# Modulation products on column groups, convolution read from PSUM, half of the one-hots on ScalarE

## The diff under test

- **Modulation products.** A piece's eight products go to four groups of 32 columns of the array by turns (`tile_position`), so each group accumulates two products into its own partitions (0, 32, 64, 96) of the bank. DVE then has four linked adds in place of one. `stage_mod` does the same with plain fp32 weights: no split on ACT and DVE, eight products of 128x512 for each chunk, four linked adds. Its SP list begins with the weights; bias and small table come after the second chunk and the two large tables after the fourth.
- **Convolution.** DVE reads the banks itself. The centre tap is one product over 384 tokens; each of the other six taps is two multiply-adds, one for the context tokens and one for the latent ones, cut at the edges, so that no zero columns are needed. The copies on ACT, the buffer and its memset are gone. The DVE loop is written out. PE's first z chunk waits until chunks 0 to 4 are convolved, its second for two blocks more, and the narrow product for all.
- **One-hots.** Of the eight gated tiles of a group, DVE makes four as before. ACT makes the other four: `Abs(position - key)`, then `Relu(gate - gate * distance)`, with negated keys and gates made once ahead. ACT makes those of group g + 1 ahead of the copies of group g. PE waits for two semaphores in place of one.

```diff
@@ pe_mod
             for k in range(KT):
-                mm = nc.tensor.matmul(out, COND[:, k, :], MODW[:, m % 2, k, :], start=(k == 0), stop=(k == KT - 1))
+                mm = nc.tensor.matmul(out(k % 4), COND[:, k, :], MODW[:, m % 2, k, :], start=(k < 4), stop=(k >= KT - 4),
+                                      tile_position=(0, k % 4 * 32))
@@ dve_mod
-            nc.vector.tensor_tensor(cols, cols, out, ALU.add).then_inc(s["mod_added"], 1)
+            for j in range(3):
+                c.link(nc.vector.tensor_tensor(cols, cols, out(j), ALU.add))
+            nc.vector.tensor_tensor(cols, cols, out(3), ALU.add).then_inc(s["mod_added"], 1)
@@ stage_mod, PE and DVE
+                    for m in range(chunks):
+                        pe.wait_ge(s[f"loaded{m % 2}"], 64 * (m // 2 + 1))
+                        if m >= 2:
+                            pe.wait_ge(s["added"], m - 1)
+                        for k in range(KT):
+                            j = k % 4
+                            mm = nc.tensor.matmul(PS[m % 2][32 * j:32 * j + 2, :], COND[:, k, :], RW[:, m % 2, k, :],
+                                                  start=(k < 4), stop=(k >= KT - 4), tile_position=(0, 32 * j))
+                        mm.then_inc(s["done"], 1)
+                        pe.drain().then_inc(s["used"], 1)
...
+                        c.link(nc.vector.tensor_tensor(rows[:, cols], PS[m % 2][0:2, :], bias[:, cols], ALU.add))
+                        for j in range(1, 3):
+                            c.link(nc.vector.tensor_tensor(rows[:, cols], rows[:, cols], PS[m % 2][32 * j:32 * j + 2, :], ALU.add))
+                        nc.vector.tensor_tensor(rows[:, cols], rows[:, cols], PS[m % 2][96:98, :], ALU.add)\
+                            .then_inc(s["added"], 1)
@@ stage_gdn_project, PE, ACT and DVE
-                               lambda i, j: (s["zfree"], 2 * i + j + 1), s["zdone"])
+                               lambda i, j: (s["conv"], 4 * chunks - 4 + 2 * j), s["zdone"])
...
-                            nc.scalar.activation(XC[:, n, XC_P:XC_P + SEQ], PS[n][:, 0:SEQ], ACT.Copy)
-                            nc.scalar.activation(XC[:, n, XC_S:XC_S + DEC_SEQ], PS[n][:, SEQ:TOK], ACT.Copy)\
-                                .then_inc(s["filled"], 1)
...
-                                        c.mark(nc.vector.scalar_tensor_tensor(CB[:, n, :], x, w, CB[:, n, :],
-                                                                              ALU.mult, ALU.add))
+                                    if tap == PAD:
+                                        c.mark(nc.vector.tensor_scalar(CB[:, slot, :], PS[slot][:, 0:TOK], w, None, ALU.mult))
+                                        continue
+                                    for first, last in SEGMENTS:
+                                        lo, hi = max(first, first + PAD - tap), min(last, last + PAD - tap)
+                                        y, x = CB[:, slot, lo:hi], PS[slot][:, lo + tap - PAD:hi + tap - PAD]
+                                        c.sync(but=1 if tap == side[0] else 3)
+                                        c.mark(nc.vector.scalar_tensor_tensor(y, x, w, y, ALU.mult, ALU.add))
@@ experts, ACT and DVE (ACT_GT = 4, GT = 8)
+                        for j in range(ACT_GT):
+                            nc.scalar.activation(FAR[:, j, :], IOTA, ACT.Abs, bias=SELN[:, first + j:first + j + 1])\
+                                .then_inc(s["onehot_far"], 1)
+                        for j in range(ACT_GT):
+                            tok = first + j
+                            act.wait_ge(s["onehot_far"], ACT_GT * g + j + 1)
+                            nc.scalar.activation(OHB[g % 2][:, GT - ACT_GT + j, :], FAR[:, j, :], ACT.Relu,
+                                                 bias=SELT[:, 2, tok:tok + 1], scale=GATEN[:, tok:tok + 1])\
+                                .then_inc(s["onehot_act"], 1)
...
-                        for j in range(GT):
+                        for j in range(GT - ACT_GT):
```

More of the change, by code:

```diff
@@ L487, in _ @@
                     clear_last_stage(dve, s)
-                    dve.sem_inc(s["banks_free"], 2)
-                    low_part(dve, nc.vector, s, 0, 0, range(HIGHS))
+                    c = Chain(dve, s["chain"])
                     dve.wait_ge(s["bias"], 32)
-                    def pair(i, last):
-                        for j in range(2):
-                            low_part(dve, nc.vector, s, i, j, range(HIGHS, KT))
-                            if not (last and j == 1):
-                                low_part(dve, nc.vector, s, i + j, 1 - j, range(HIGHS))
-                            dve.wait_ge(s["done"], 2 * i + j + 1)
-                            cols = ds(2 * CHUNK * i + j * CHUNK, CHUNK)
-                            nc.vector.tensor_tensor(rows[:, cols], PS[j][0:2, :], bias[:, cols], ALU.add)\
-                                .then_inc(s["added"], 1)
-                            dve.drain().then_inc(s["banks_free"], 1)
-                    for i in range(chunks // 2 - 1):
-                        pair(i, False)
-                    pair(chunks // 2 - 1, True)
+                    for m in range(chunks):
+                        dve.wait_ge(s["done"], m + 1)
+                        cols = slice(m * CHUNK, (m + 1) * CHUNK)
+                        c.link(nc.vector.tensor_tensor(rows[:, cols], PS[m % 2][0:2, :], bias[:, cols], ALU.add))
[3 more added lines that the diff above has]
+                            .then_inc(s["added"], 1)
         NORM_ROWS = BIG[:, 4096:4096 + 5 * D].rearrange("p (a n) -> p a n", a=5)
@@ L781, in _ @@
                     for m in range(3):
-                        dve_mod(dve, s, m, MP)
+                        dve_mod(dve, c, s, m, MP)
                     dve.wait_ge(s["tables"], 1)
@@ L1196, in _ @@
                     clear_last_stage(dve, s)
[L1197 to L1198 removed]
+                    dve.sem_inc(s["banks_free"], 8)
                     c = Chain(dve, s["chain"])
                     dve.wait_ge(s["tapcopy"], 1)
[L1201 to L1217 removed]
@@ new lines, in _ @@
+                    side = [tap for tap in range(CONV_K) if tap != PAD]
+                    for chunk in range(chunks):
+                        for pair in range(2):
+                            at = 4 * chunk + 2 * pair
+                            dve.wait_ge(s["done"], at + 2)
+                            dve.wait_ge(s["silu"], at + 2)
+                            for tap in [PAD] + side:
+                                for n in range(2):
+                                    slot, w = (at + n) % 8, WC[:, at + n + tap * QBLK:at + n + tap * QBLK + 1]
+                                    if tap == PAD:
[6 more added lines that the diff above has]
+                                        c.mark(nc.vector.scalar_tensor_tensor(y, x, w, y, ALU.mult, ALU.add))
```

114 lines of the change are left out of this document (44 added, 70 removed).

## What the kernel has to compute

```python
mod = silu(cond) @ w_mod + b_mod                     # cond: 2 rows (context, latent); 6*1024 columns
sh1, sc1, g1, sh2, sc2, g2 = split(mod, 6)
h = rmsnorm(x, norm1) * (1 + sc1) + sh1
proj = h @ w_in                                      # feeds three mixers
o_ret  = retention(...)                              # 4 heads, forward and backward
o_diff = diff_attention(...)                         # 8 heads
g_qkv  = silu(centred_dwconv(g_qkv, gdn_conv))       # 3072 channels, 7 taps over the tokens,
                                                     # context and latent tokens apart, zero outside
o_gdn  = gated_delta_rule(g_q, g_k, g_v, ...)
x = x + g1 * (sum(sigmoid(m_g) * merged(o_ret, o_diff, o_gdn)) @ w_out)
h = rmsnorm(x, norm2) * (1 + sc2) + sh2
x = x + g2 * peer_ffn(h)                             # 128*128 experts, 16 of them for each of 8 heads
```

## Baseline

| | us |
|---|---|
| median of 3 runs | 4743.91 (4742.27 to 4745.16) |
| the profiled execution | 4743.94 |
| its span, first to last instruction | 4742.1 |
| mean granted clock of TensorE | 0.927 |

### Profiler output for the unedited kernel

How to read it: one execution, slowest core, us unless ns; L and a number is a source line. 1 busy time by engine, 2 the same in 40 slices (tenths; PEclk the granted TensorE clock), 3 DMA queues, 4 the chain that set the end, 5 groups by cost and what they waited for, 6 DMA issues and landing times. The chain is left out here.

```text
span 4742.1 us, 62627 instructions
## 1 busy us (share of the span) xinstructions
PE 4033.1 (85%) x20680; PEld 3324.5 (70%) x20680; DVE 2862.9 (60%) x5850; ACT 1452.5 (31%) x2898; POOL 1713.5 (36%) x1392
## 2 busy tenths in 40 slices
PE   6888788687979959999878887886878899599998
PEld 4567487566778848888645664775666788588886
DVE  4112548565168996678941134485652698966698
ACT  4333433222231122224343334332223311222244
POOL 2245154332532303344432441543334333033453
PEclk8999998797989999999989999987979899999999
DMA  5333231000328819999753332310013288299997
GB/s 194 108 124 108 89 115 65 15 6 20 119 90 295 330 72 339 354 355 365 293 175 117 116 117 98 108 63 5 6 36 120 91 311 296 83 352 357 357 369 278
DMA packets 335074, 819.36 MB, mean 173 GB/s; under 512 B 29548, under 2 KB 109500, under 8 KB 332732
## 3 DMA queue, kind: packets, MB, share of 16 engines
q1 hardware_dynamic: 258772, 530.74, 31.7%
q0 software_dynamic: 73728, 268.47, 15.1%
q10 hardware_dynamic: 2304, 16.78, 0.9%
HBM read 791.15 MB, written 24.74 MB: 172 GB/s over the span
## 5 line engine op out<-in xcount | busy, mean ns | idle before, releaser
L298 POOL TENSOR_TENSOR weight_ring_low<-weight_ring,weights_high 128x512 fp32r<-128x512 f32 x608 | 824.5, 1364 | 1330.3 <-ACT weights_high L270 1329.4
L2090 PE MATMUL bank<-work,weight_ring 128*128 128x256 f32 x4096 | 905.2, 379 | 1.6 <-ACT gates_z L2187 1.6
L2090 PEld LDWEIGHTS bank<-work,weight_ring 128*128 128x128 f32 x4096 | 778.8, 190 | 109.6 <-issue 1.9
L270 ACT ACTIVATE weights_high<-weight_ring 128x512 fp32r<-128x512 f32 x672 | 414.6, 630 | 791.6 <-PE bank L323 538.5
L322 PE MATMUL bank<-weights_high,h_features_high 128*128 128x512 f32 x960 | 387.5, 404 | 57.4 <-POOL weight_ring_low L298 35.5
L2106 PE MATMUL bank<-expert_low,expert_gates_split 128*128 128x512 f32 x1024 | 401.5, 392 | 0.0
L323 PE MATMUL bank<-weights_high,h_features_low 128*128 128x512 f32 x960 | 382.6, 399 | 0.0
L326 PE MATMUL bank<-weight_ring_low,h_features_high 128*128 128x512 f32 x960 | 382.1, 398 | 0.0
L322 PEld LDWEIGHTS bank<-weights_high,h_features_high 128*128 128x128 f32 x960 | 185.6, 193 | 111.8 <-POOL weight_ring_low L298 61.5
L339 PE MATMUL bank<-h_features_high,weights_high 128*128 128x384 f32 x640 | 227.0, 355 | 41.6 <-POOL weight_ring_low L298 37.2
L1216 DVE SCALAR_TENSOR_TENSOR work<-work 128x390 f32<-128x390 f32 x288 | 255.7, 960 | 0.0
(11 more groups left out here) (406 smaller groups left out, 8210.9 us busy)
## 6 DMA issues: line engine op xcount, KB each, us to landing
weight_ring<-in_peer_u_columns_dram SPq DMA_DIRECT2D x256, 512.0 KB, 6.1
weight_ring<-in_peer_v_dram SPq DMA_DIRECT2D x256, 512.0 KB, 5.9
weight_ring<-in_w_in_dram SPq DMA_DIRECT2D x208, 512.0 KB, 5.4
weight_ring<-in_w_mod_dram SPq DMA_DIRECT2D x32, 1024.0 KB, 5.2
weight_ring<-in_w_branch_dram SPq DMA_DIRECT2D x48, 512.0 KB, 6.7
weight_ring<-in_w_mod_dram SPq DMA_DIRECT2D x32, 512.0 KB, 6.6
weight_ring<-in_peer_wq_dram SPq DMA_DIRECT2D x32, 512.0 KB, 5.6
merged<-gate_matrix_rest SPq DMA_DIRECT2D x32, 512.0 KB, 7.8
```

Source lines behind the costliest of these rows:

```text
L270: nc.scalar.activation(WH[:, k % HIGHS, :], RW[:, j, k, :], ACT.Copy).then_inc(s["high"], 1)
L298: ops.tensor_tensor(RWL[:, j, k, :], RW[:, j, k, :], WH[:, k % HIGHS, :].bitcast(F32), ALU.subtract)\
L2090: mm = nc.tensor.matmul(PS[4 + p % 2][:, b * DENSE:(b + 1) * DENSE], UR[:, q % RB, k * P:(k + 1) * P], HTF[:, k, :], start=(k == 0), stop= ...
```

## A guess before measuring

No engine bounds the whole; each stage has its own bound. Gains of 5.8 + 8.4 + 13 + 17.5 + 9 = 53.7 us per layer, 107 in two, took 4744 to 4636, range 4606 to 4700.

## Timing with the edit

The kernel now needs 2.4% less time.

The changed kernel takes 4630.72 us (median of 4 runs, 4621.84 to 4634.6) against 4743.09; the ratio is 0.9764, 95% interval 0.9752 to 0.9777. The forecast was 4636 with 4606 to 4700 around it. The total is right, and that is luck: as the stages show, the terms of `stage_mod` with the norm stage behind it, retention and diff were together some 9 us per layer too large, those of the convolution and the one-hots together some 9 us too small.

A forecast was written before the change was run, and what follows sets the result against it.

The forecast's parts named there:

- Column groups side by side: Modulation pieces: four groups work at once, so 16 records take four rounds, about 1.05 us in place of 3.62.
- Rivals 1, 2 and 3: Modulation groups take turns (4725, 0.07); each record waits for the last to leave (4839, 0.03); fourth not parallel (4656, 0.05).
- stage_mod, near: 5.8: Modulation stage at the start of each layer: ends at 44.2, gain 5.8 us per layer, bounds 3.5 and 7.5.
- the last at 35.2: stage_mod: weights flow from about 13.4, and 16 loads at 1.36 us put the last at 35.2.
- Retention, term: stage_retention: shorter waits between heads and cheaper pieces, gain 8.4 us per layer, bounds 5 and 11.
- Diff, term: stage_diff: cheaper pieces less DVE's added adds, gain 13 us per layer, bounds 9 and 17; last unit 2.2.
- 1.3 for each of six: stage_diff: each of six middle pieces gains 1.3 us, as adds lengthen a unit by 1.5 in place of 2.90.
- Rival 7: PE falls to the lower clock for whole stages, retention and diff: 54 us per layer, total 4744, chance 0.03.
- Convolution, term: Convolution stage: a chunk takes 19.0 us against 24.0, gain 17.5 per layer, bounds 15 and 20.
- The main question: Convolution: whether the 8.6 us per chunk that POOL costs DVE goes when it reads PSUM; taken as gone.
- The 65 ns more for each operation: Convolution: reading a bank would cost a chunk 3.4 us, the stage some 17; as a rival 4670, chance 0.05.
- One-hots, term: Experts' one-hots: ACT becomes the bound at 3.55 us per group against 3.85, gain 9 per layer, bounds -3 and 19.

The follow-up runs named there:

- the first experiment: Kernel before with only the modulation part: 4707.79 us, ratio 0.992. Its second explanation: the convolution stage leaves something behind that helps the delta rule.

## Afterwards

### Why the prediction was right, and where it was not

- **Column groups side by side: right.** 1.04 us for a piece, forecast 1.05; the four adds as costed. Rivals 1, 2 and 3 are out.
- **stage_mod, near: 5.8 against 4.5 and 6.4.** The load rate of 1.36 held. The step that failed is "the last at 35.2", which took the loads as one stream from 13.4: it came at 37.03. About half of the 1.8 lies in the first eight quarters, whose cause no run shows, and half in the eight behind them, which waited for a free slot. The norm stage gave 1.5 and 0.5 back, for which the sum had no term.
- **Retention, term too large: 8.4 against 6.4 and 4.7.** The terms as listed give 8.05, not 8.4. The chain between heads is as forecast: the results of the last head come 8.9 us sooner in the first layer, and the last 16 state products, which wait for the last piece to be added, start 8.1 sooner (66.0 us into the stage in place of 74.1), 6.5 in the second. The step that failed is that what stands behind them keeps its time. Their pace sets ACT's copies and the store that end the stage, and PE comes to them after 3.84 idle at a lower clock, 5.32 us for 16 records in place of 3.72. Before, then after:

```profile
251.59 3.72 PE L874 MATMUL bank<-work 128*128 128x256 f32 x16 [0.50 <-DVE gdn_states L444]
```

```profile
241.07 5.32 PE L864 MATMUL bank<-work 128*128 128x256 f32 x16 [3.84 <-DVE gdn_states L442]
```

- **Diff, term too large: 13 against 8.** Four of the six middle units with a piece gained 1.34, forecast 1.3. Two steps failed. The first is that the rest keeps its time: TensorE lost its clock and five units without a piece lengthened by 2.6 us together; the pieces multiplied twice show the cause. The second is 1.3 for each of six: the first two of them, among the first eight units, had taken 4.81 and 5.00 before and not 5.84, and gained 0.44 and 0.51. The last unit gained 1.2 (1.95 in the second layer), not 2.2. Rival 7 named the lower clock, but for whole stages; it came in part (0.78 in diff and 0.79 in retention, 0.90 and 0.89 before).
- **Convolution, term too small: 17.5 against 22.2.** The main question, whether POOL's interference goes, was answered rightly from the earlier trace rows, and two experiments show it. Three sizes were off: the pair took 9.22, not 9.5, which is 3 us over five chunks; DVE starts 21.9 us into the stage, where the sum had 22.8 (24.2 before), since it no longer waits for the copies of the first blocks, which the prediction had costed at nothing; and z and what stands behind it take 46.3 in place of 48.4, where the sum had up to 2 less. The Trainium skill's advice to copy PSUM input to SBUF first where many operations follow ("VectorE: DVE Perf Modes", Rules for kernel authors) fits the trace only where POOL is idle: a pair took 7.7 copied and 9.22 from the bank, but beside POOL 12.0 and 9.22; and even without POOL's part the stage with the copies took 164.4, the other 159.5. The 65 ns more for each operation that the prediction worked out from that page's table are not seen in the multiply-adds: 24 of 190 columns on average have a pitch of (7.84 - 0.41)/23 = 0.32, and operations in SBUF have 0.256 at 128 columns and 0.535 at 390. The centre tap does pay for the bank, 1.14 - 0.61 = 0.53 at 384 columns where L1213 in SBUF had 0.76 - 0.42 = 0.34 at 390; the prediction had both.
- **One-hots, term too small: 9 against 13.5.** `Relu` has the pitch of 0.385 that was taken; the two copies cost 0.53 by their pitch, not 0.68, so a group takes 3.39 on average.
- **The delta rule was not forecast, and whether it is a gain stays open.** The same instructions took 292.9 to 294.6 us in 9 of 28 profiled passes of this study (14 kernels, two layers), at a granted clock of 0.84 or 0.85, and 298.1 to 300.4 in the other 19, at 0.82 or 0.83. The changed kernel's profiled execution had the short form twice, which fits its 4621.84 beside a median of 4630.72; the same kernel with the order of the groups changed had 299.6 and 298.8. So it is not a fixed effect of the change. But all 9 short passes stand in the ten kernels whose convolution reads PSUM, and the four kernels with the old convolution have none in 8. That leaves room for the second explanation of the first experiment, that the stages ahead make the short form more likely. Against it, three of the 34 executions of the kernel before, none of them profiled, took 4729.1 to 4732.7, some 10 to 13 us below the others' usual 4742. What decides between the two forms is open.

### What to carry to other kernels

Where two engines share work on SBUF, compare one operation's shortest and longest duration in the trace before costing it: the old convolution was the faster form alone (7.7 us a pair) and the slower one beside POOL (12.0), and reading PSUM cured it. When products are made cheaper on TensorE, look at what its idle time does to its own clock in the same stage, down to the products and stores that end it, and cost each unit from its own row and not from its neighbour's. Split work between engines by counting pitches on both, and try the neighbouring split: three of eight was better than four, two groups better than four.

### What was not expected of the hardware

Products of one column group that stand next to each other in PE's list did not hold up the other groups: with the order 0 0 1 1 2 2 3 3 sixteen records took 1.06 us, as with 0 1 2 3 0 1 2 3 (1.04). And the interference of POOL and DVE goes both ways: POOL's subtraction of 2 columns took 778 ns on average beside the convolution in SBUF, and 195 ns beside the one that reads PSUM:

```profile
L301 POOL TENSOR_TENSOR weight_ring_low<-weight_ring,weights_high 128x2 fp32r<-128x2 f32 x59 | 11.5, 195 | 119.9 <-ACT weights_high L265 119.9
```
